# Retention's units as two chunks of 256 tokens with carried state, and attention's sums over keys for four steps at once

## The edit

A unit of 512 tokens is computed as two chunks of 256. Scores and products with V stay inside a chunk; the second chunk takes the first one's keys and values from the state, which is updated twice in a unit (`st`, `state`, `cast`, with a second buffer Sb). The tables of decay are made for 256 tokens. In SEQ, the first update stands after the gates, the second at the unit's end; the last unit of a head now has the first one too. In unit 0 the gates now stand together ahead of the outputs. In attention, `sums` is called by a new list SUMS, which gathers steps until at least four of one (head, R) are there or their unit ends; `pv` keeps WORK. An exponential waits for the sum as well as the product that last read its tile.

```diff
@@ -135,9 +135,9 @@
     kd = buf("kd", O + 79 * KB, [2, 512], BF16)
     vtok = buf("vtok", O + 83 * KB, [4, 512], BF16)
     ktok = buf("ktok", O + 87 * KB, [4, 256], BF16)
-    sT = buf("sT", O + 89 * KB, [1280], BF16)
+    sT = buf("sT", O + 89 * KB, [768], BF16)
     Sf = buf("Sf", O + 92 * KB, [2, 512], F32)
-    Sb = buf("Sb", O + 96 * KB, [2, 512], BF16)
+    Sb = [buf("Sb0", O + 96 * KB, [2, 512], BF16), buf("Sb1", O + 81 * KB, [2, 512], BF16)]
     sq_a = buf("sq_a", O + 98 * KB, [4, 512], BF16)
     xn_r = [buf(f"xn{r}", O + (102 + 8 * r) * KB, [8, 512], BF16) for r in RNG]
     maskt = [buf(f"maskt{i}", O + (134 + 2 * i) * KB, [512], F32) for i in range(2)]
@@ -149,11 +149,15 @@
     xs = xr
     yT = [buf(f"yT{r}", BIG + r * 16 * KB, [16, 512], BF16) for r in RNG]
 
-    SBLK = [[(0, 0)], [(1, 512), (3, 896)], [(2, 1024)]]
-    ST_AT = {0: 0, 1: 512, 3: 896, 2: 1024}
+    SBLK = [[(0, 0), (1, 256)], [(2, 384), (3, 640)]]
+    ST_AT = {0: 0, 1: 256, 2: 384, 3: 640}
+    HALVES = range(2)
+
+    def width(jb):
+        return 256 - 128 * (jb % 2)
 
     UE = [(u, e) for u in UNITS_A for e in EC]
-    US = [(u, d) for u in UNITS_A if u % 4 < 3 for d in range(2)]
+    US = [(u, hf, d) for u in UNITS_A for hf in HALVES if u % 4 < 3 or hf == 0 for d in range(2)]
     e_x0 = {k: dma_ev(f"x0{k}_in", ["in"]) for k in "ab"}
     e_x = [dma_ev(f"x{r}_in", ["in"]) if r else None for r in RNG]
     e_ktab = dma_ev("ktab_in", UNITS_A)
@@ -180,8 +184,8 @@
     a_vt = ev("a_vt", UE)
     a_g = ev("a_g", UE)
     a_sg = ev("a_sg", UE)
-    a_S = ev("a_S", [(u, n) for u in UNITS_A for n in range(3)])
-    a_sT = ev("a_sT", [(u, jb) for u in UNITS_A for jb in (0, 1, 3, 2)])
+    a_S = ev("a_S", [(u, n) for u in UNITS_A for n in range(2)])
+    a_sT = ev("a_sT", [(u, jb) for u in UNITS_A for jb in range(4)])
     a_tr = ev("a_tr", UNITS_A)
     a_ktok = ev("a_ktok", UNITS_A)
     a_o = ev("a_o", UE)
@@ -201,15 +205,18 @@
         go = [(k, u, e) for e in EC for k in ("g", "o")]
         t = [("v", u, n) for n in range(4)]
         t += [("ys", u - 1)] if u else [("stat", 1)]
-        t += [("S", u, n) for n in range(3)] + [("tr", u)]
+        t += [("S", u, n) for n in range(2)] + [("tr", u)]
+        g = [("g", u, e) for e in EC]
+        o = [("o", u, e) for e in EC]
+        st = [[("st", u, hf, d) for d in range(2)] for hf in HALVES]
         if u == 0:
-            t += go + [("stat", 2)] + qk
+            t += g + st[0] + o + [("stat", 2)] + qk
         else:
-            t += [("g", u, e) for e in EC] + qk + [("o", u, e) for e in EC]
+            t += g + st[0] + qk + o
         if u == 1:
             t += [("stat", 3)]
         if u % 4 < 3:
-            t += [("st", u, d) for d in range(2)]
+            t += st[1]
         return t
 
     SEQ = [("stat", 0)] + [("qk", 0, j) for j in range(4)] + [t for u in UNITS_A for t in slot_tasks(u)]
@@ -370,9 +377,9 @@
                 pe.wait_ge(a_kd.sem, a_kd[u, 1])
                 pe.wait_ge(a_qd.sem, a_qd[u, 1])
             for jb, at in SBLK[n]:
-                w = 512 - 128 * jb
+                end = jb // 2 * 256 + 256
                 for d in range(2):
-                    m = pe.matmul(PS(bank_a("S", u, n), w, at - SBLK[n][0][1]), lhsT=kd[:, d, jb * 128:(jb + 1) * 128], rhs=qd[u % 2][:, d, jb * 128:512],
+                    m = pe.matmul(PS(bank_a("S", u, n), width(jb), at - SBLK[n][0][1]), lhsT=kd[:, d, jb * 128:(jb + 1) * 128], rhs=qd[u % 2][:, d, jb * 128:end],
                                   start=(d == 0), stop=(d == 1))
             m.then_inc(*a_S.inc((u, n)))
 
@@ -388,22 +395,25 @@
             bank = bank_a("o", u, e)
             if e == 0:
                 pe.wait_ge(a_vt.sem, a_vt[u, 3])
-                pe.wait_ge(a_sT.sem, a_sT[u, 2])
-                if r > 0:
-                    pe.wait_ge(a_Sb.sem, a_Sb[u - 1, 1])
-            if r > 0:
-                for d in range(2):
-                    pe.matmul(PS(bank), lhsT=Sb[:, d, es], rhs=qd[u % 2][:, d, :], start=(d == 0), stop=False)
-            for jb in range(4):
-                m = pe.matmul(PS(bank, 512 - 128 * jb, 128 * jb), lhsT=vtok[:, jb, es], rhs=sT[:, ST_AT[jb]:ST_AT[jb] + 512 - 128 * jb], start=(r == 0 and jb == 0), stop=(jb == 3))
+                pe.wait_ge(a_sT.sem, a_sT[u, 3])
+                pe.wait_ge(a_Sb.sem, a_Sb[u, 0, 1])
+            for hf in HALVES:
+                cross = r > 0 or hf > 0
+                if cross:
+                    for d in range(2):
+                        pe.matmul(PS(bank, 256, 256 * hf), lhsT=Sb[1 - hf][:, d, es], rhs=qd[u % 2][:, d, 256 * hf:256 * hf + 256], start=(d == 0), stop=False)
+                for jb in (2 * hf, 2 * hf + 1):
+                    w = width(jb)
+                    m = pe.matmul(PS(bank, w, 128 * jb), lhsT=vtok[:, jb, es], rhs=sT[:, ST_AT[jb]:ST_AT[jb] + w], start=(not cross and jb == 0), stop=(jb % 2 == 1))
             m.then_inc(*a_o.inc((u, e)))
 
-        def st(u, d):
+        def st(u, hf, d):
             if d == 0:
                 pe.wait_ge(a_ktok.sem, a_ktok[u])
-            for jb in range(4):
-                m = pe.matmul(PS(bank_a("st", u, d)), lhsT=ktok[:, jb, d * 128:(d + 1) * 128], rhs=vtok[:, jb, :], start=(jb == 0), stop=(jb == 3))
-            m.then_inc(*a_st.inc((u, d)))
+                pe.wait_ge(a_vt.sem, a_vt[u, 3])
+            for jb in (2 * hf, 2 * hf + 1):
+                m = pe.matmul(PS(bank_a("st", u, hf, d)), lhsT=ktok[:, jb, d * 128:(d + 1) * 128], rhs=vtok[:, jb, :], start=(jb % 2 == 0), stop=(jb % 2 == 1))
+            m.then_inc(*a_st.inc((u, hf, d)))
 
         pe.wait_ge(e_cmat.sem, e_cmat["in"])
         for i, task in enumerate(SEQ):
@@ -449,6 +459,11 @@
             act.activation(out=rstd_a, in_=PS(bank_a("stat", r)), func=AF.Ln, bias=epsb, scale=1.0).then_inc(*a_ln.inc(r))
             act.wait_ge(a_ln.sem, a_ln[r])
             act.activation(out=rstd_a, in_=rstd_a, func=AF.Exp, scale=-0.5).then_inc(*a_rs.inc(r))
+
+        def cast(u, hf):
+            for d in range(2):
+                act.wait_ge(a_Sf.sem, a_Sf[u, hf, d])
+                act.copy(out=Sb[hf][:, d, :], in_=Sf[:, d, :]).then_inc(*a_Sb.inc((u, hf, d)))
 
         act.preload_act_table_set("natural_log_exp_and_others")
         act.wait_ge(e_x0["b"].sem, e_x0["b"]["in"])
@@ -481,12 +496,10 @@
                     act.wait_ge(a_t.sem, a_t[u - 1, e])
                 act.activation(out=sg_a[:, e, :], in_=PS(bank_a("g", u, e)), func=AF.Silu).then_inc(*a_sg.inc((u, e)))
 
-            if u > 0:
-                for e in EC:
-                    silu(e)
             for e in EC:
-                if u == 0:
-                    silu(e)
+                silu(e)
+            cast(u, 0)
+            for e in EC:
                 act.wait_ge(a_o.sem, a_o[u, e])
                 if u > 0 and e == 0:
                     act.wait_ge(a_ys.sem, a_ys[u - 1])
@@ -495,9 +508,7 @@
                 act.preload_act_table_set("natural_log_exp_and_others")
                 root(u + 2)
             if u % 4 < 3:
-                for d in range(2):
-                    act.wait_ge(a_Sf.sem, a_Sf[u, d])
-                    act.copy(out=Sb[:, d, :], in_=Sf[:, d, :]).then_inc(*a_Sb.inc((u, d)))
+                cast(u, 1)
 
     def A_pre(dve, u):
         dve.wait_ge(a_sq.sem, a_sq[u, 3])
@@ -548,11 +559,23 @@
             h = u // 4
             if u % 4 == 0:
                 dve.wait_ge(e_mask[h % 2].sem, e_mask[h % 2][h])
-            for n in range(3):
+            for n in range(2):
                 dve.wait_ge(a_S.sem, a_S[u, n])
                 for jb, at in SBLK[n]:
-                    w = 512 - 128 * jb
+                    w = width(jb)
                     dve.tensor_tensor(out=sT[:, at:at + w], in0=PS(bank_a("S", u, n), w, at - SBLK[n][0][1]), in1=maskt[h % 2][:, 0:w], op=ALU.mult).then_inc(*a_sT.inc((u, jb)))
+
+        def state(u, hf):
+            for d in range(2):
+                dve.wait_ge(a_st.sem, a_st[u, hf, d])
+                i = US.index((u, hf, d))
+                if i >= 2:
+                    dve.wait_ge(a_Sb.sem, a_Sb[US[i - 2]])
+                if u % 4 == 0 and hf == 0:
+                    dve.tensor_copy(out=Sf[:, d, :], in_=PS(bank_a("st", u, hf, d))).then_inc(*a_Sf.inc((u, hf, d)))
+                else:
+                    dve.scalar_tensor_tensor(out=Sf[:, d, :], in0=Sf[:, d, :], scalar=GAMMA[u // 4] ** 256, in1=PS(bank_a("st", u, hf, d)),
+                                             op0=ALU.mult, op1=ALU.add).then_inc(*a_Sf.inc((u, hf, d)))
 
         dve.wait_ge(e_x0["a"].sem, e_x0["a"]["in"])
         for c in range(4):
@@ -571,8 +594,10 @@
             if u == 0:
                 xnorm(1)
                 npre(2)
+                state(u, 0)
             else:
                 A_y(dve, u - 1)
+                state(u, 0)
                 if u < 15:
                     for j in range(4):
                         rot(u + 1, j)
@@ -588,16 +613,7 @@
                 for j in range(4):
```

(35 more changed lines are left out.)

## The program it belongs to

```python
    def step(state, qkv):
        qc, kc, vc = qkv
        s = jnp.einsum('bihd,bjhd->bhij', qc, kc) * decay_mask[None]
        inner = jnp.einsum('bhij,bjhe->bihe', s, vc)
        cross = jnp.einsum('bihd,bhde->bihe', qc * q_decay[None, :, :, None], state)
        new_state = (state * chunk_decay[None, :, None, None]
                     + jnp.einsum('bjhd,bjhe->bhde', kc * k_decay[None, :, :, None], vc))
        return new_state, inner + cross
...
        s = jnp.einsum('bqhcd,bkhcd->bhcqk', qb, k_sh).astype(jnp.float32)
        s = jnp.where(kpos[None, :] <= qpos[:, None], s, -jnp.inf)
        p = jax.nn.softmax(s, axis=-1)
        a = p[:, :, 0] - lam * p[:, :, 1]
        return jnp.einsum('bhqk,bkhe->bqhe', a.astype(v_sh.dtype), v_sh)
```

## Where the time went without the edit

| what | value |
|---|---|
| time, median of 3 | 2275.58 us |
| profiled execution, its own time | 2294.74 us |
| its span, slowest core | 2293.0 us (the cores: 2253.8 to 2293.0) |
| TensorE busy | 2044.2 us (89%) |
| VectorE busy | 1224.1 us (53%) |
| ScalarE busy | 1100.3 us (48%) |
| GpSimd busy | 666.8 us (29%) |
| chain that ended last | TensorE 73%, VectorE 9%, issue 6%, DMA 6%, ScalarE 4% |

### Profiler output for the unedited kernel

The page is one execution under the profiler, slowest core; times in us unless marked ns, Lnnn a source line. Parts: engine busy times, 40 slices in busy tenths (PEclk is TensorE's granted clock), DMA queues, the critical chain, the costliest instruction groups (busy, mean ns, idle before and its releaser), DMA issues.

```text
span 2293.0 us, 31832 instructions; the slowest of 8 cores (2253.8 to 2293.0 us)
## 1 busy us (share of the span) xinstructions
PE 2044.2 (89%) x10362; PEld 886.8 (39%) x10568; DVE 1224.1 (53%) x1521; ACT 1100.3 (48%) x1480; POOL 666.8 (29%) x586
## 2 busy tenths in 40 slices
PE   4799999999999989999838999999878899999994
PEld 1344444444434434444313333333233344444441
DVE  3754444543377734984275333444326877269714
ACT  2343444443445534444244666677766455444421
POOL 2411111112234311542121322233224433135313
PEclk9878899999999999999969999999998999999997
DMA  9243141323224542463412111111332344525642
GB/s 233 60 83 79 38 97 47 74 40 80 74 56 83 85 79 48 74 147 69 88 73 40 45 47 39 38 59 45 75 92 79 80 81 72 91 46 101 131 71 88
DMA packets 56798, 173.64 MB, mean 76 GB/s; under 512 B 4160, under 2 KB 4544, under 8 KB 55360
## 3 DMA queue, kind: packets, MB, share of 16 engines
q0 software_dynamic: 25440, 94.51, 24.4%
q1 hardware_dynamic: 31200, 77.08, 10.1%
HBM read 249.17 MB, written 16.91 MB: 116 GB/s over the span
## 4 chain that ended last, share of the span: by engine, by line
PE 73%; DVE 9%; issue 6%; DMA 6%; ACT 4%; POOL 1%; DVEq 0%; another core or an unknown queue 0%; ACTq 0%; POOLq 0%; SPq 0%
PE psum L897 22%; PE psum L904 13%; PE psum L633 6%; PE psum L1336 6%; PE psum L365 5%; PE psum L349 5%; PE psum L357 5%; PE psum L1578 4%; PE psum L1542 2%; DVE hbf L1044 2%; PE psum L1567 2%; DMA x<-xT 1%; PE psum L398 1%; DMA wd<-w_down 1%; ACT pT L1628 1%
## 5 line engine op out<-in xcount | busy, mean ns | idle before, releaser
L897 PE MATMUL psum<-xnh,wu 128*128 128x512 bf16 x2759 | 614.6, 381 | 19.4 <-DVE xnh L1017 5.5
L897 PEld LDWEIGHTS psum<-xnh,wu 128*128 128x128 bf16 x2816 | 275.7, 98 | 355.5 <-issue 31.0
L904 PE MATMUL psum<-mT,wd 128*128 128x512 bf16 x1380 | 308.0, 382 | 10.8 <-DMA wd<-w_down 9.2
L1628 ACT ACTIVATE pT<-psum 128x1024 bf16<-128x1024 f32 (+1 forms) x288 | 264.1, 970 | 71.9 <-PE psum L1542 71.6
L852 POOL TENSOR_TENSOR mT<-sgf,acc 128x1024 bf16<-128x1024 bf16 x88 | 192.9, 2192 | 325.2 <-DVE acc L1084 325.2
L1081 DVE SCALAR_TENSOR_TENSOR acc<-psum,small,acc 128x1023 f32<-128x1023 f32 x176 | 225.6, 1282 | 65.0 <-ACT acc L976 55.7
L976 ACT ACTIVATE acc<-psum,small 128x1022 f32<-128x1022 f32 (+1 forms) x176 | 209.3, 1202 | 88.5 <-PE psum L897 62.9
L1084 DVE SCALAR_TENSOR_TENSOR acc<-psum,small,acc 128x1022 f32<-128x1022 f32 x176 | 225.6, 1282 | 20.1 <-DVE acc L1081 2.3
L904 PEld LDWEIGHTS psum<-mT,wd 128*128 128x128 bf16 x1408 | 138.4, 99 | 179.3 <-issue 16.8
L1036 DVE TENSOR_TENSOR sqa<-sqa,sqd 128x512 bf16<-128x512 bf16 x56 | 23.8, 425 | 246.3 <-ACT sqd L994 246.3
L991 ACT ACTIVATE hbf<-psum,small 128x512 f32<-128x512 f32 x64 | 44.0, 687 | 206.7 <-PE psum L904 206.7
(11 more groups left out here) (165 smaller groups left out, 2593.5 us busy)
## 6 DMA issues: line engine op xcount, KB each, us to landing
wu<-w_up POOLq DMA_DIRECT2D x88, 512.0 KB, 5.5
wd<-w_down POOLq DMA_DIRECT2D x32, 704.0 KB, 6.9
rzb<-z_rows SPq DMA_DIRECT2D x32, 512.0 KB, 3.7
ktab_sb<-ktab SPq DMA_DIRECT2D x16, 512.0 KB, 3.5
qtab_sb<-qtab SPq DMA_DIRECT2D x16, 512.0 KB, 3.6
xs<-xT SPq DMA_DIRECT2D x4, 2048.0 KB, 9.9
x_spill<-x SPq DMA_DIRECT2D x4, 2048.0 KB, 13.8
xs<-x_spill SPq DMA_DIRECT2D x4, 2048.0 KB, 8.2
```

The lines of the kernel that those rows point to most:

```text
L897: m = pe.matmul(PS(bb + rr), lhsT=self.wu[ws][:, kc, j * 128:(j + 1) * 128], rhs=self.xnh[:, kc, rr * 512:(rr + 1) * 512], start=(kc == 0) ...
L904: m = pe.matmul(PS(self.dbank(i)), lhsT=self.wd[dc % 2][:, k, :], rhs=self.mT[:, k, rr * 512:(rr + 1) * 512], start=(k == 0), stop=(k == 21))
L1628: act.activation(out=pT[i % NP][:, :, c0:c1], in_=psum[:, bank * 512:bank * 512 + 1024].rearrange("p (a b) -> p a b", a=2)[:, :, c0:c1], f ...
```

## A guess before measuring

TensorE was taken to bound both retention and attention; 14.5 us from fewer columns, minus 3 for unit 0's delay, plus 6 from attention's drains gave 17.5 us saved, so 2258 us, range 2250 to 2267.

## On the chip

Change in run time: +0.42%.

| what | before | after |
|---|---|---|
| time, median of all executions timed side by side | 2275.74 us (8) | 2285.7 us (8) |
| ratio of the comparable executions | | 1.0042, 95% interval 1.0027 to 1.0057 |
| span of the profiled execution's slowest core | 2293.0 us | 2284.3 us |
| TensorE busy | 2044.2 us | 2043.8 us |
| VectorE busy | 1224.1 us | 1237.1 us |

Forecast were 2258 us and a faster kernel; measured is one slower by 0.42%.

A forecast was written before the change was run, and what follows sets the result against it.

The forecast's parts named there:

- Fewer columns at 0.42 ns each, narrow matmuls at no extra cost: Retention on TensorE: net 32,768 moving columns leave at 0.42 ns a column, 13.8 us at full clock.
- the forecast of 14.5 us: Retention's saving from fewer columns: 14.5 to 15 us at the stretch's 0.93 clock, 13.8 us at full clock.
- Unit 0 delayed by about 3 us: Retention's unit 0: outputs now wait for its half state, until about 70 us, moving qk of unit 1 by about 3 us.
- In later units four gate tiles and the qk tiles cover the new updates and casts: Retention after unit 0: TensorE's gate and qk tiles hide the new state updates and casts; no loss was counted.
- 6 us of drains in attention: Attention's sums: groups fall from 18 to 10 a head, about 0.11 us drain each; 7 us, of which 6 expected.
- The strongest way to slower: Retention: update and cast (about 2.5 us) uncovered in all 16 units, 40 us on against 20 saved, 2295 us; slower: 0.04.

The follow-up runs named there:

- the experiment made for it: Changed kernel with unit 1's qk tiles ahead of unit 0's outputs: 0.9946; kernel before with six more VectorE products lengthening its stop: 1.0035; both on chip C.

## Afterwards

### Why the prediction was wrong

**The main cause of the measured slowdown is the clock of a pair of cores, which the sum had no term for.** In each of the 7 executions of the changed kernel that the ratio 1.0042 rests on, at least one pair of neighbouring cores had a mean clock of 0.946 to 0.953 (a fallen pair; the other cores had 0.958 to 0.965), and the slowest core ended at 2280 to 2287 us; the profiled one shows such a pair at 0.81 of full clock from 77.6 to 239.3 us. The undisturbed cores of the same execution ended at 2243.7 to 2268.8 us. The executions of before that it was compared with took 2271.7 to 2281.6 us; their clocks are not on record, but in later runs on two chips the kernel before took 2268 to 2278 us with no fallen pair and 2287 to 2299 with one. So, as far as the times tell, fallen executions were compared with ones that were not. With the changed kernel run again on two chips, beside the kernel before, the ratio was 0.9991 both times (0.9942 to 1.004, and 0.9977 to 1.0005). And like with like, on the first of these two chips, it was faster: 2288.2 against 2295.6 us with a fallen pair, 2263.0 (a single execution) against 2272.5 with none.

**Whether the change makes the falls more frequent is not settled.** On one chip kernels with the new retention had a fallen pair in 9 of 19 executions, those with the old one in 9 of 35; on a second in 19 of 23 against 13 of 22. If executions are taken as independent, both together (a test stratified by chip, z = 2.3) would come about by chance some 2 times in 100; the first 7 of 7 point the same way. Counted by pairs of cores it is 11 of 76 against 9 of 140 on the first of these chips, and 40 of 92 against 22 of 88 on the second. The traces give a hint of the place. In unit 0 the outputs now wait 5.1 to 6.6 us for the first state, and every core of the five profiles with that wait has half clock for 6.8 us (one core 10.2) along with it, where the kernel before has 3.4 us or none. The six pairs of those profiles that fell early fell at 77.6 to 80.4 us, 4 to 7 us after full clock came back; in the kernel before and with the new sums alone pairs fell at 59 and at 102 to 104 us, never there. That is a further occasion to fall, seen, but not shown to be the cause: the experiment made for it met a chip without such falls. Against it stands that one pair of those profiles fell only at 133 us, and that with the stop lengthened to 10 or 11 us the pair that fell did so at 138 us, some 60 us after the stop's half clock.

The Trainium skill, page "TensorE: Matmul & The Clock Gate", section "Seeing it yourself", tells of a current limiter that, once three cores of a die run dense matmuls, takes the whole die to 13/16 of the clock and holds it while the load lasts. The level of 0.81 agrees with the traces here. That it holds the whole die while the load lasts does not: in the changed kernel's profile only two of four cores of a die had it, and it ended after 162 us with TensorE 100% busy.

**What the change is worth on undisturbed cores: about 6 us, not 17.5.** Mean spans of all cores outside fallen pairs: before 2262.9 us, new retention alone 2258.2, new sums alone 2257.8 on one chip; before 2261.8, whole change 2256.2 on a second; 2261.7 and 2255.4 (cores 4 to 7) on the third. The two halves alone gained 4.7 and 5.1 us, more together than the 5.6 to 6.3 of the whole; why is not shown. The terms one by one, from starts in the traces of undisturbed cores:

- *Fewer columns at 0.42 ns each, narrow matmuls at no extra cost: right.* Eleven units, from unit 4 on, have 23,552 fewer columns, 9.9 us; their span went from 300.4 to 290.8 us. Over four units in the middle it is 108.9 against 105.6, at full clock: the low mean clock of 0.93 that the forecast of 14.5 us used belongs to the first 261 us of a core that had fallen (1.00 from 262 to 620 us).
- *Unit 0 delayed by about 3 us: right in kind, and 4 measured.* From the first v tile to the sum of squares of unit 0 TensorE took 63.1 us, before 59.0. The norm sums, two copies and two casts stand in line as forecast. The step left out that the clock is at half behind such a stop, for 6.8 us where it was 3.4 or none. That the stop matters is shown by runs: with it taken out (unit 1's qk tiles ahead of the outputs) the kernel was 0.54% faster than before on a chip where the change as it stands gained 0.09%. The kernel before with 3.7 us of VectorE's work added ahead of its stop, which grew from 1.4 to 3.0 us to 5.6 to 6.6, was 0.35% slower: mean spans grew by 6.6 to 8.2 us, of which retention shows about 4.5 (465.3 to 469.8 us, in profiles of two chips); where the rest arises is not shown.
- *"In later units four gate tiles and the qk tiles cover the new updates and casts": wrong for the last unit*, which has no qk tiles. TensorE waits 1.88 us there for the cast, and from the sum of squares of unit 14 to the output projection takes 16.3 us instead of 14.7, where fewer columns should have saved 0.4. The rest of unit 1 and units 2 and 3 gave 1.7 us in all, of 3.0 by their columns; TensorE's wait there for VectorE's squares of the last norm grew from 3.7 to 4.5 us. Retention as a whole, first v tile to output projection: 465.3 to 459.7 us, 5.6 saved of 11.5.
- *6 us of drains in attention: saved on TensorE, about half of it lost again in waits for ScalarE.* Counted from each matmul's start to the next, waits included, the time that TensorE spends on sums fell by about 11 us (56.4 to 45.8) and that on scores rose by about 12 (114.3 to 126.7), the projections and products taking 2.5 less (means of the undisturbed cores). The views of TensorE's waits on core 1 in attention name the wait: before, with the whole change, and with the new sums alone:

```profile
PE psum L1542 <- ACT pT L1628: 9.2, 16, 1.2
```

```profile
PE psum L1573 <- ACT pT L1660: 14.9, 40, 1.2
```

```profile
PE psum L1557 <- ACT pT L1644: 15.4, 40, 1.2
```

Scores waited for exponentials 16 times before and 40 times with the new sums (19 times, 10.3 us, with the new retention alone). The likely reason, read from the order of the slots and not tested: a slot without sums is shorter on TensorE, so it reaches the next slot's second scores, which reuse PSUM banks, before ScalarE has taken the exponentials that were there. Attention's length, means of 8 cores: 455.2 us before and 451.9 with the new sums alone; 456.9 with the new retention alone and 453.6 with both, in one profile each. So the sums saved 3.3 us either way. Undisturbed cores end 5.1 us earlier with the sums alone; 3.3 of that is in attention, the rest was not located.

The Trainium skill, page "TensorEngine Tiling (Array Packing)", section "Key Properties", says that changing the tiling mode drains TensorE. The trace agrees, as far as it shows a fixed cost for each change: 0.33 us for eight quarter-array sums, 0.55 for sixteen, so 0.11 us a group do not scale with the work.

The strongest way to slower that the forecast named, updates and casts uncovered in all 16 units, did not happen; they are uncovered in two, the first and the last.

### What to carry to other kernels

Ahead of a forecast of half a per cent on eight cores, look at every core's mean clock and span: if before's own cores differ by 20 us at a clock of 0.948 against 0.963, the slowest core's time is a draw, and a median over 8 executions can turn the sign; compare executions, or cores, of the same clock. A stop of TensorE early in the program can cost more than its length: 3.7 us of work added ahead of one cost 6.6 to 8.2 us of mean span on one chip, though 4.9 us added to a stop of about 6 us cost 5.6 to 6.5 us of the slowest core and 1.8 us of undisturbed cores' mean span on another. When work is moved behind a chain of two other engines, look at the first and last instance of the loop, where the work that covers it elsewhere is missing.

### What the runs showed of the hardware that was not expected

- A granted clock of 0.81 for 159 to 162 us in both cores of a neighbouring pair at once (0 and 1, 2 and 3, and so on), starting 3 to 7 us after a return from half to full clock, seen in retention alone, and ending with TensorE still fully busy. It costs the pair's slower core 23 to 25 us (2291 against 2268 us, and 2292 against 2267, in the kernel before on two chips).
- Chips differ in this: among executions of the kernel before the long fall came in 5 of 24 on one, in 13 of 22 on another, and was in none of the three profiles taken on a third, where mostly the cores 0 to 3 had short falls of 2.5 to 17 us through the whole program.
